# Down projection split by output columns between the two halves of TensorE, and a final norm on 128 partitions

### What is the reference?

```python
h2 = rmsnorm(x, norm_ffn_g[l])                      # x: 512 tokens x 2048
gt, val = jnp.split(h2 @ w_ffn_up[l], 2, axis=-1)   # 2048 -> 2 x 5632
gt = depthwise_conv(gt, ffn_dw_w[l], ffn_dw_b[l])
x = x + (jax.nn.silu(gt) * val) @ w_ffn_down[l]     # 5632 -> 2048
...
y = x * rsqrt(mean(x * x) + EPS) * norm_final_g     # the final rmsnorm
```

### Which lines change?

A down chunk's every block `kk` is now used twice: its columns 0 to 255 go with the lower half of the array to partitions 0 to 63 of bank `n`, columns 256 to 511 with the upper half to partitions 64 to 127. Each bank then has 128 partitions x 256 columns of finished output, with no partial sums left to add. The last chunk is done in the same manner, still block by block as its four pieces arrive.

The final norm works on that layout: squares of 128 x 256 for each bank, `y_total` on TensorE adds the four partial sums and those of the two halves and puts the total on both halves, and VectorE makes the mean square from PSUM. The gain is loaded as two tiles and spread over 128 partitions. ScalarE scales banks 0 and 1 in one instruction and issues their two stores itself; VectorE does banks 2 and 3, and SyncE issues their two stores.

```diff
-            for n, ready, count in ((2, y_right_ready, 1), (0, y_left_ready, 1), (3, y_right_ready, 2),
-                                    (1, y_left_ready, 2)):
-                sp.wait_ge(ready, count)
-                sp.dma_start(y[:, block_cols(n)], x_res[0:OWN, block_cols(n)]).then_inc(y_stored, 16)
-            sp.wait_ge(y_stored, 16 * DQ)
+            sp.wait_ge(y_right_ready, 2)
+            for s in range(2):
+                sp.dma_start(y_columns(s, 2), y_out[OWN * s:OWN * s + OWN, 2:4, :]).then_inc(y_stored, 16)
+            sp.wait_ge(y_stored, 16 * 4)
...
+            pool.wait_ge(gfin_loaded, 16 * 2)
+            for s in range(2):
+                pool.partition_broadcast(g_fin[s][:, :, :], g_fin[s][0:1, :, :], channels=P).then_inc(gfin_spread, 1)
             pool.wait_ge(y_ms_ready, 1)
-            root(y_rstd[0:OWN, :], y_ms[0:OWN, :]).then_inc(y_rstd_ready, 1)
+            root(y_rstd[:, :], y_ms[:, :]).then_inc(y_rstd_ready, 1)
...
-            def row_copy(n):
-                act.wait_ge(chunk_used, down_chunk(last if n < 3 else last - 1) + n + 1)
-                act.wait_ge(chunk_used, NEAR_FREE)
-                act.activation(low_rows[0:OWN, n, :], bank[n][OWN:2 * OWN, :], ACT.Copy).then_inc(rows_copied, 1)
...
             def y_squares(n):
...
+                act.wait_ge(chunk_used, down_chunk(last) + n + 1)
                 if n >= 2:
                     act.wait_ge(y_squared, n - 1)
...
+                act.activation(y_junk[:, n % 2, :], bank[n][:, 0:SIDE_W], ACT.Square,
+                               accum_out=y_part[:, n:n + 1]).then_inc(y_squared, 1)
...
+            for n in range(DQ):
                 y_squares(n)
...
             act.wait_ge(y_rstd_ready, 1)
...
+            act.wait_ge(xg_ready, 2)
+            act.activation(y_out[:, 0:2, :], y_out[:, 0:2, :], ACT.Copy, scale=y_rstd[:, :]).then_inc(y_left_ready, 1)
+            act.wait_ge(y_left_ready, 1)
+            for s in range(2):
+                act.dma_start(y_columns(s, 0), y_out[OWN * s:OWN * s + OWN, 0:2, :]).then_inc(y_stored, 16)
...
+            dve.wait_ge(gfin_spread, 2)
+            dve.tensor_copy(g_fin[0][OWN:P, :, :], g_fin[1][OWN:P, :, :]).then_inc(gfin_placed, 1)
+            for n in range(3):
+                y_gain(n)
+            dve.wait_ge(y_totalled, 1)
+            mean_square(y_ms[:, :], bank[7][:, 0:1], D).then_inc(y_ms_ready, 1)
+            dve.wait_ge(xg_ready, 3)
             dve.wait_ge(y_rstd_ready, 1)
...
+            dve.tensor_scalar(y_out[:, 2, :], y_out[:, 2, :], y_rstd[:, :], None, ALU.mult).then_inc(y_right_ready, 1)
+            dve.scalar_tensor_tensor(out=y_out[:, 3, :], in0=bank[3][:, 0:SIDE_W], scalar=y_rstd[:, :],
+                                     in1=g_fin[0][:, 3, :], op0=ALU.mult, op1=ALU.mult).then_inc(y_right_ready, 1)
...
-            def fold_rows(n):
...
-            def down_last():
...
+            def y_total():
+                for n in range(DQ):
+                    pe.wait_ge(y_squared, n + 1)
+                    for s in range(2):
+                        ins = pe.matmul(bank[7][OWN * s:OWN * s + OWN, 0:1], fold[:, :], y_part[:, n:n + 1],
+                                        start=n == 0, stop=n == DQ - 1)
+                ins.then_inc(y_totalled, 1)
+
+            def sides(c, n, own, last):
+
+                if c not in PIECED:
+                    pe.wait_ge(chunk_loaded[RING_SLOT[c]], 16 * RING_TURN[c])
                 for kk in range(KQ):
...
+                    if c in PIECED:
+                        pe.wait_ge(piece_loaded[c][kk], 16)
+                    for s in range(2):
+                        a = WIDE * kk + SIDE_W * s
+                        ins = pe.matmul(bank[n][OWN * s:OWN * s + OWN, 0:SIDE_W], own[:, kk, :],
+                                        w_raw[RING_SLOT[c]][:, a:a + SIDE_W], start=False,
+                                        stop=last and kk == KQ - 1)
                 ins.then_inc(chunk_used, 1)
...
-                    halves(c, bank[n], 0, f_u[:, r % 2, :, :], False, r == ROUNDS - 2 and n == 3)
+                    sides(c, n, f_u[:, r % 2, :, :], r == ROUNDS - 1)
```

More of the change, by code:

```diff
@@ L53 @@
 CHUNK = KQ * WIDE
+SIDE_W = WIDE // 2
 ROUNDS = FFN // WIDE
@@ L274 @@
 GATE_FREE = max(c for c in range(MIX_C) if RING_SLOT[c] == GATE_SLOT) + 1
-NEAR_FREE = max(c for c in range(N_CHUNKS) if RING_SLOT[c] == NEAR_SLOT) + 1
 EARLY_FREE = max(c for c in range(MIX_C) if RING_SLOT[c] == EARLY_SLOT) + 1
@@ L340, in build @@
         h2_plain = at("h2_plain", [KD, MIX], F32, r_gates[0])
-        g_fin = at("g_fin", [D], F32, r_k)
+        g_fin = [at(f"g_fin{s}", [DQ, SIDE_W], F32, r_k + s * 4 * KB) for s in range(2)]
         glu = at("glu", [2, CONV_CH], F32, r_x)
@@ L387, in build @@
         sq_junk = at("sq_junk", [1, WIDE], F32, r_loc + 9 * KB)
-        low_rows = at("low_rows", [DQ, WIDE], F32, r_cn)
-        y_junk = at("y_junk", [2, WIDE], F32, r_loc)
+        y_out = at("y_out", [DQ, SIDE_W], F32, r_bias)
+        y_junk = at("y_junk", [2, SIDE_W], F32, r_loc)
         k_rope = [at(f"k_rope{n}", [KV_HEADS, HALF], F32, r_kt + n * KB) for n in range(3)]
@@ L436, in build @@
         y_part = tiny("y_part", DQ)
-        y_ss = tiny("y_ss", 1)
         y_ms = tiny("y_ms", 1)
         y_rstd = tiny("y_rstd", 1)
-        y_early = tiny("y_early", 1)
         bank = [ctx.enter_context(nc.psum_tensor(f"bank{b}", [P, WIDE], F32)) for b in range(8)]
@@ L465, in build @@
         gfin_spread = sem("gfin_spread")
+        gfin_placed = sem("gfin_placed")
         consts_made = sem("consts_made")
@@ L554, in build @@
         u_ready = sem("u_ready")
-        rows_copied = sem("rows_copied")
-        y_added = sem("y_added")
+        y_totalled = sem("y_totalled")
         y_squared = sem("y_squared")
@@ L574, in block_cols, with y_columns @@
             return slice(WIDE * n, WIDE * n + WIDE)
+        def y_columns(s, n):
+            return y.rearrange("t (n s c) -> t n s c", n=DQ, s=2)[:, n:n + 2, s, :]
         block = ctx.enter_context(nc.Block())
@@ L645, in _ @@
                     sp.wait_ge(chunk_used, G_FIN_FREE)
-                    sp.dma_start(g_fin[0:1, :], g_final.partition_broadcast(1)).then_inc(gfin_loaded, 16)
+                    for s in range(2):
+                        sp.dma_start(g_fin[s][0:1, :, :], g_final.partition_broadcast(1).rearrange(
+                            "p (n s c) -> p n s c", n=DQ, s=2)[:, :, s, :]).then_inc(gfin_loaded, 16)
             for r in range(ROUNDS - 3, ROUNDS):
@@ L717, in _ @@
             root(h_rstd[0:MIX, :], h_ms[0:MIX, :]).then_inc(h_rstd_ready, 1)
-            pool.wait_ge(gfin_loaded, 16)
-            pool.partition_broadcast(g_fin[0:OWN, :], g_fin[0:1, :], channels=OWN).then_inc(gfin_spread, 1)
+            pool.wait_ge(gfin_loaded, 16 * 2)
+            for s in range(2):
+                pool.partition_broadcast(g_fin[s][:, :, :], g_fin[s][0:1, :, :], channels=P).then_inc(gfin_spread, 1)
             pool.wait_ge(y_ms_ready, 1)
-            root(y_rstd[0:OWN, :], y_ms[0:OWN, :]).then_inc(y_rstd_ready, 1)
+            root(y_rstd[:, :], y_ms[:, :]).then_inc(y_rstd_ready, 1)
         @block.scalar
@@ L1042, in _ @@
             last = ROUNDS - 1
-            def row_copy(n):
-                act.wait_ge(chunk_used, down_chunk(last if n < 3 else last - 1) + n + 1)
-                act.wait_ge(chunk_used, NEAR_FREE)
-                act.activation(low_rows[0:OWN, n, :], bank[n][OWN:2 * OWN, :], ACT.Copy).then_inc(rows_copied, 1)
             def y_squares(n):
[L1050 to L1055, removed]
+                act.wait_ge(chunk_used, down_chunk(last) + n + 1)
                 if n >= 2:
                     act.wait_ge(y_squared, n - 1)
-                act.activation(y_junk[0:OWN, n % 2, :], src, ACT.Square,
-                               accum_out=y_part[0:OWN, n:n + 1]).then_inc(y_squared, 1)
+                act.activation(y_junk[:, n % 2, :], bank[n][:, 0:SIDE_W], ACT.Square,
+                               accum_out=y_part[:, n:n + 1]).then_inc(y_squared, 1)
             for c in range(FFN_C, N_CHUNKS):
@@ L1075, in _ @@
                         run(r)
[L1076 to L1079, removed]
+            for n in range(DQ):
                 y_squares(n)
-            y_squares(2)
-            y_squares(3)
             act.wait_ge(y_rstd_ready, 1)
[L1084 to L1087, removed]
+            act.wait_ge(xg_ready, 2)
[3 more added lines that the diff above has]
+                act.dma_start(y_columns(s, 0), y_out[OWN * s:OWN * s + OWN, 0:2, :]).then_inc(y_stored, 16)
         @block.vector
@@ L1422, in u_product @@
                                   f_sum[:, :, :].rearrange("p f t -> p (f t)"), ALU.mult).then_inc(u_ready, 1)
[L1424 to L1427, removed]
             def y_gain(n):
@@ L1431, in y_gain @@
                 if n == 0:
-                    dve.wait_ge(gfin_spread, 1)
-                piece = x_res[0:OWN, block_cols(n)]
```

(40 more changed lines are left out.)

### Where does the old version spend its time?

The page is one execution under the profiler, slowest core; times in us unless marked ns, Lnnn a source line. Parts: engine busy times, 40 slices in busy tenths (PEclk is TensorE's granted clock), DMA queues, the critical chain, the costliest instruction groups (busy, mean ns, idle before and its releaser), DMA issues.

```text
span 780.2 us, 7101 instructions; the slowest of 8 cores (770.2 to 780.2 us)
## 1 busy us (share of the span) xinstructions
PE 706.8 (91%) x2794; PEld 346.1 (44%) x2794; DVE 353.6 (45%) x444; ACT 277.6 (36%) x374; POOL 35.6 (5%) x30
## 2 busy tenths in 40 slices
PE   4997999899899889999999999999988888798865
PEld 3886876566554346555543333333322223132221
DVE  4775377887699998899821101011011010101102
ACT  5564376677871539866701101001001010101103
POOL 0230110410000000000000000000000000010000
PEclk9998999999999999999999999999999999999999
DMA  8999259999899999999999999999999999999994
GB/s 239 294 336 326 106 176 314 335 349 352 296 326 339 340 344 333 328 320 349 344 336 344 340 328 344 343 341 334 342 341 337 339 343 345 342 331 342 347 329 168
DMA packets 36310, 248.92 MB, mean 319 GB/s; under 512 B 4301, under 2 KB 5135, under 8 KB 6671
## 3 DMA queue, kind: packets, MB, share of 16 engines
q1 hardware_dynamic: 35026, 244.60, 92.8%
q10 hardware_dynamic: 1252, 3.87, 1.9%
HBM read 247.93 MB, written 0.52 MB: 318 GB/s over the span
## 4 chain that ended last, share of the span: by engine, by line
PE 43%; DVE 19%; DMA 18%; issue 14%; ACT 4%; POOL 0%; SPq 0%; POOLq 0%; ACTq 0%; DVEq 0%
DMA w_raw<-w_up_dram 13%; DVE w_low L1106 10%; PE bank L1495 10%; PE bank L1504 8%; PE bank L1486 4%; PE bank L1488 4%; PE bank L1487 4%; PE bank L1519 4%; PE bank L1520 3%; PE bank L1521 3%; DMA g_fin<-g_final_dram 3%; DVE conv_prod L1200 2%; DVE c_near L1202 2%; ACT w_high L752 2%; DMA kv_x<-xt_all_dram 2%
## 5 line engine op out<-in xcount | busy, mean ns | idle before, releaser
L1106 DVE TENSOR_TENSOR w_low<-w_raw,w_high 128x2048 fp32r<-128x2048 f32 x86 | 194.8, 2285 | 41.7 <-ACT w_high L752 41.0
L752 ACT ACTIVATE w_high<-w_raw 128x2048 fp32r<-128x2048 f32 x86 | 163.0, 1911 | 47.2 <-PE bank L1488 31.6
L1495 PE MATMUL bank<-w_raw,h_plain 128*66 128x512 f32 x352 | 153.8, 593 | 6.8 <-DMA w_raw<-w_up_dram 6.8
L1409 DVE TENSOR_SCALAR f_sum<-f_near,par 128x64 f32<-128x64 f32 x44 | 10.8, 309 | 213.7 <-ACT f_near L1030 213.7
L1504 PE MATMUL bank<-w_raw,f_u 128*64 128x512 f32 x344 | 81.6, 601 | 21.7 <-DMA w_raw<-w_down_dram 21.6
L1495 PEld LDWEIGHTS bank<-w_raw,h_plain 128*66 128x66 f32 x352 | 47.4, 138 | 109.6 <-issue 106.6
L1504 PE MATMUL bank<-w_raw,h_plain 128*64 128x512 f32 x352 | 81.6, 600 | 7.4 <-DMA w_raw<-w_up_dram 7.3
L1486 PE MATMUL bank<-w_high,loc_high 128*66 128x512 f32 (+1 forms) x192 | 78.5, 409 | 8.5 <-DVE w_low L1106 8.5
L1020 ACT ACTIVATE f_gate<-bank,gate_scale 66x512 f32<-66x512 f32 x11 | 7.5, 684 | 219.2 <-PE bank L1495 219.2
L1487 PE MATMUL bank<-w_low,loc_high 128*66 128x512 f32 (+1 forms) x192 | 76.2, 397 | 0.0
L1488 PE MATMUL bank<-w_high,loc_low 128*66 128x512 f32 (+1 forms) x192 | 76.2, 397 | 0.0
(11 more groups left out here) (185 smaller groups left out, 670.7 us busy)
## 6 DMA issues: line engine op xcount, KB each, us to landing
w_raw<-w_up_dram SPq DMA_DIRECT2D x88, 1024.0 KB, 33.1
w_raw<-w_in_dram SPq DMA_DIRECT2D x63, 1024.0 KB, 14.8
w_raw<-w_down_dram SPq DMA_DIRECT2D x43, 1024.0 KB, 33.4
w_raw<-w_out_dram SPq DMA_DIRECT2D x16, 1024.0 KB, 10.7
w_raw<-w_attn_o_dram SPq DMA_DIRECT2D x8, 1024.0 KB, 14.6
w_raw<-w_conv_o_dram SPq DMA_DIRECT2D x8, 1024.0 KB, 8.7
kv_x<-xt_all_dram SPq DMA_DIRECT2D x3, 1024.0 KB, 15.7
gates<-b_in_dram ACTq DMA_DIRECT2D x2, 528.0 KB
```

Of the source, the lines that this page charges most:

```text
L752: act.activation(high, w_raw[s][:, :], ACT.Copy).then_inc(high_split, 1)
L1106: dve.tensor_tensor(low[:, :], raw[:, :], high, ALU.subtract).then_inc(low_split, 1)
L1495: ins = pe.matmul(ps, tokens[:, k0 + kk, :], w_raw[RING_SLOT[c]][:, block_cols(kk)], start=first and kk == 0, stop=last and kk == KQ - 1)
```

### How long did it take before?

| what | value |
| --- | --- |
| median of 2 runs (780.15 to 780.86) | 780.5 us |
| the profiled execution's own time | 781.99 us |
| its span on the slowest core (cores: 770.2 to 780.2) | 780.2 us |
| TensorE matmul busy | 706.8 us (91%) |
| VectorE busy | 353.6 us (45%) |
| ScalarE busy | 277.6 us (36%) |
| GpSimd busy | 35.6 us (5%) |
| read from HBM | 247.93 MB, 318 GB/s over the span |

### What was predicted before the run?

The prediction took the weights to bound the kernel, and the order of work to set the end only after the last arrive. 780.5 - 1.1 - 0.7 = 778.7 us; it predicted 778.8, 8 times in 10 between 777.2 and 781.0 us.

### What happened to the run time?

New time over old: 0.9985, so close to no change.

| kernel | median, us | ratio to the kernel before (95% interval) |
| --- | --- | --- |
| before | 780.9 | 1 |
| after | 779.9 | 0.9985 (0.9979 to 0.9992) |

The change makes the kernel faster by 0.15%, about 1.2 us. The table's medians contain disturbed executions, which the ratio leaves out. The profiled executions have spans of 780.2 us before and 778.5 us after, but the eight cores of one execution lie 10.0 and 8.0 us apart, by when their weights arrive. The end of the kernel can be read to a tenth of a microsecond, because it repeats on the eight cores: from the last matmul to the end of the span it takes 6.79 to 6.86 us before, and 7.04 to 7.10 us after (7.42 us on one core).

What follows compares the result with a forecast made beforehand.

Steps and rivals of the forecast that it cites:

- its two gains: At the kernel's end: 1.1 us won in the last two chunks, and 0.7 us in the chain after the last matmul.
- The stream sets the rounds: Feed-forward rounds: four down chunks add 1.1 us to a round with 6.1 us to spare, so the stream doesn't notice.
- The last chunk: Last chunk takes about 2.2 us instead of 3.60, the chunk before it 0.3 us more: 1.1 us won.
- the cost of the doubled weight loads: Down chunks: sixteen passes of 256 columns at 0.14 us each, 2.2 us a chunk, where eight of 512 took 1.94.
- The rival forecast: Down chunks: halves don't overlap, 3.6 us a chunk, twelve at the end add 0.5 us each, about 787 us; no own chance.
- The sum over the halves and the root: Last matmul to root's end: 1.66 us, less 0.25 for the square, plus 0.5 for a small matmul: 1.9 us.
- The stores: Root to last store's issue: 2.0 us instead of 3.0, with two issues on each of two queues; landing stays 2.2 us.
- The row copies: Row copies, with additions and the fold, were hidden under the stream, so no gain was counted for them.

### Why was the prediction right in its range and wrong in one of its two gains?

**The main cause.** The change gains because the last chunk of weights, which nothing follows, runs on both halves of the array at once: it takes 1.72 us instead of some 3.45. With the last chunk put back on one half alone (its upper half's share going to an unused bank), and the rest of the change kept, the last two chunks took 5.40 us instead of 3.67, and the ratio to the kernel before was 1.0011 (0.9995 to 1.0027) in place of the change's 0.9985 (0.9979 to 0.9992). The chain behind the last matmul (the norm and the stores) gives 0.3 us of the 1.7 back. The sum, 1.4 us, agrees with the measured 1.2 us.

**The stream sets the rounds: borne out, but hardly tested.** The forecast was that the down chunks inside the stream get 0.3 us slower each, without any effect. They mostly didn't get slower: 347 of 352 took 1.95 us, after 1.94. With the DMA engines full, TensorE waited 23.6 us in all for down weights, about as it had (21.6 us). The five slower ones, of up to 3.7 us, ran at a lower granted clock.

**The last chunk: right in its mechanism, too small in size.** 1.1 us was forecast and 1.70 us measured. The term mis-sized was the cost of the doubled weight loads: it was put at 0.14 us a pass, from passes of 64 columns that load 128 columns of weights each. Passes of 256 columns that alternate between the halves follow each other every 0.11 us (sixteen in 1.72 us, back to back), and a chunk by itself takes 1.95 us, not 2.2. The rival forecast, that 256 columns are too few for the halves to overlap, so that a chunk takes 16 times 0.23 us (3.7 us; the prediction has 3.6), falls with the same number.

**The sum over the halves and the root: nearly right.** The forecast was 1.9 us from the last matmul to the root's end; it is 1.75 us, after 1.66.

**The stores: wrong.** The step that failed is that the chain ends with the last store's issue plus a landing that "stays 2.2 us". By it two queues were to shorten 5.2 us behind the root to 4.2 us: 2.0 to the end of the issues and 2.2 of landing. Measured are 5.37 us, 2.4 and 3.0. What bounds this stretch is the flow of 0.52 MB, for some 2.5 us at 200 GB/s and more, between the first issue and 0.8 us of completion; the issues run beside it. Three runs show this. With the stores of the kernel before issued from two queues, the issues took 1.0 us less and the stretch stayed at 5.17 us (before, 5.16). With the new kernel storing half of the bytes it fell from 5.37 to 3.76 us. With pieces of 2 KB instead of 1 KB in the new kernel it fell only by 0.17 us. The change starts the flow later: the first store waits for a scaling of 512 columns of 128 partitions or two of 256 (0.79 us instead of 0.54 behind the root), and its first data comes 1.33 us after the start of its issue instead of 1.14. It then flows for 0.2 us less.

The Trainium skill, DMA: Bandwidth & Descriptors, section "Anatomy of one DMA — SWDGE (gpsimd) path", splits a transfer's time into a fixed part of about 2.0 us and a part that grows with the bytes. That fit is for another issuing path than this one, but the trace has both kinds of part: with half of the bytes the flow fell from 2.46 to 1.33 us, while the completion behind it stayed at 0.8 us. The start wasn't fixed here: from the first issue to the first data it was 0.81 us instead of 1.33.

**The row copies: right that they were hidden, blind to why.** These are the copies of the banks' upper halves, which the change drops. The forecast gave it nothing for that. In the kernel before they are hidden indeed, behind the slow last chunk. With that chunk on both halves and the old layout kept (a share of one bank left out), ScalarE was 0.37 us late for the last square and VectorE another 0.18 us for its sum, the root ended 2.20 us after the last matmul instead of 1.66, and the ratio was 0.9987 (0.9974 to 1.0001), for 1.7 us less on TensorE. In the new layout, without copies and additions, the chain up to the root is only 0.1 us longer behind the same faster chunk, and not 0.55; what dropping them is worth there wasn't measured by itself.

So the forecast of 778.8 us for 780.5 us before, 1.7 us less (its sum gives 778.7), stood near the measured 1.2 us by luck: two errors partly cancel, 0.6 us too little in the last chunk, and 1.0 us too much in the chain behind it.

### What carries over to other kernels?

In a kernel like this one, where TensorE waits for a full stream of weights, its efficiency costs nothing until the last chunk; there each pass counts in full, so look at how the last chunk uses the array. Behind it, ask for each side job that was hidden (copies, adds) whether it is still hidden when the chunk gets faster. For the final stores, add up when the first data can start, how long the bytes flow, and the completion; more queues shorten the issues only, and here the issues weren't on the path.

### What did the runs show of the hardware?

- Two halves of the array with passes of 256 float32 columns that alternate between them take as long as with passes of 512: 1.95 and 1.94 us for a chunk, though the weight loads doubled from 8 to 16, each of 0.14 us. They are hidden.
- Five of the 352 down chunks on the eight cores took longer, and their time goes with the granted clock: sixteen passes took 3.68 us at 0.51, nearly the lower of its two levels, where they take 1.95 us at 1.00.
- The halves didn't keep to the program's order. Eight passes for the lower half and then eight for the upper took 2.64 us (on seven cores of eight), where all sixteen on the lower half took 3.45 us (5.40 less 1.95) and sixteen alternating ones took 1.72 us. The rows of that run show starts of small matmuls on the lower half (766.71 us) ahead of passes of the chunk that precede them in the program (766.92 us). The Trainium skill, TensorE: Matmul & The Clock Gate, section "The mechanism", has matmuls start and end in program order; the starts in these rows differ, and the measurement decides here. How far one half can run ahead wasn't measured by itself.
- Stores of 0.52 MB per core, from all eight cores at their own times, flowed at some 200 GB/s with the DMA engines nearly full, and in the kernel after at 332 GB/s in one late half-microsecond. Why the rate rises there stays open.
